# First loads as float32 through SyncE, gates of two groups taken weight tile by weight tile, and four output projections behind gates 14 to 16

## What was changed

The first x tiles and the weights of the first units are loaded by SyncE as float32 in five pieces into staging buffers, and VectorE casts all of them; the x tiles of group 1 go the same way. GpSimd's queue starts with the later loads, once the fourth piece has landed. TensorE waits for casts, chunk by chunk, and runs 16 dummy matmuls ahead (26 before) and three after chunks 1 and 3 (five after chunk 4 before). The gates of groups 0 and 1 alternate from gate 4 on, so that gate 14 is the last of group 0 and gate 15 the last of group 1. Projections 0 to 3 stood behind gates 11, 13, 14 and 15; now 0 stands behind gate 14, 1 and 2 behind 15, and 3 behind 16. There are as many projections among the gates as before.

```diff
-PIECES = [(0, 3), (3, 5), (5, 7), (7, 8)]
+PIECES = [(0, 2), (2, 4), (4, 6), (6, 7), (7, 8)]
...
-VORD = ([(0, 0), (0, 1), (1, 0), (1, 1)] + [(0, dt) for dt in range(2, 8)] + [(1, dt) for dt in range(2, 8)]
+VORD = ([(0, 0), (0, 1), (1, 0), (1, 1)] + [(g, dt) for dt in range(2, 8) for g in (0, 1)]
         + [(g, dt) for g in (2, 3, 4) for dt in range(8)])
-WO_AFTER = {11: 1, 13: 1, 14: 1, 15: 1, 17: 1, 19: 1, 21: 1, 23: 1, 25: 1, 27: 1, 29: 1, 31: 1, 35: 1, 39: 1}
+WO_AFTER = {14: 1, 15: 2, 16: 1, 18: 1, 20: 1, 21: 1, 23: 1, 25: 1, 27: 1, 29: 1, 31: 1, 35: 1, 39: 1}
...
         def sp_prog(e):
-            e.dma_start(out=xfirst[:].rearrange("p a b -> p (a b)"), in_=xT_d[:, 0:1536]).then_inc(sem("ld_xf"), 16)
+            for q, (k0, k1) in enumerate(PIECES):
+                e.dma_start(out=xfirst[:, k0:k1, :].rearrange("p a b -> p (a b)"), in_=xT_d[:, 512 * k0:512 * k1]).then_inc(sem("ld_first%d" % q), 16)
+                e.dma_start(out=wstage[:, k0:k1, :].rearrange("p a b -> p (a b)"), in_=wfirst_d[:, NK * 256 * k0:NK * 256 * k1]
+                            ).then_inc(sem("ld_first%d" % q), 16)
+            for q in range(2):
+                e.dma_start(out=xsecond[:, 4 * q:4 * q + 4, :].rearrange("p a b -> p (a b)"), in_=xT_d[:, 4096 + 2048 * q:6144 + 2048 * q]
+                            ).then_inc(sem("ld_xT1_%d" % q), 16)
...
         def pool_prog(e):
-            pool_first(e)
-            pool_second(e)
+            e.wait_ge(sem("ld_first3"), 32)
             pool_wup(e, 0, 3)
...
             for kc, j in steps:
-                if g == 0 and j == 0 and kc in [k0 for k0, k1 in PIECES]:
-                    e.wait_ge(sem("ld_first%d" % [k0 for k0, k1 in PIECES].index(kc)), 32 if kc else 16)
-                if g == 0 and j == 0 and kc < 3:
-                    e.wait_ge(sem("d_xf"), kc + 1)
-                if g == 1 and j == 0 and kc % 4 == 0:
-                    e.wait_ge(sem("ld_xT1_%d" % (kc // 4)), 16)
+                if j == 0:
+                    e.wait_ge(sem("d_x2" if g else "d_first"), kc + 1)
...
-                if g == 0 and j == NK - 1 and kc == 4:
-                    pe_awake(e, b + 1, 5, False)
+                if g == 0 and j == NK - 1 and kc in (1, 3):
+                    pe_awake(e, b + 1, 3, False)
...
         def pe_prog(e):
             e.wait_ge(sem("d_zero"), 1)
-            pe_awake(e, 7, 26, True)
+            pe_awake(e, 7, 16, True)
...
         def dve_prog(e):
...
-            e.wait_ge(sem("ld_xf"), 16)
-            for kc in range(3):
-                e.tensor_copy(out=hT[0][:, kc, :], in_=xfirst[:, kc, :]).then_inc(sem("d_xf"), 1)
-            for u in range(TABLE_U):
+            for q, (k0, k1) in enumerate(PIECES):
+                e.wait_ge(sem("ld_first%d" % q), 32)
+                for kc in range(k0, k1):
+                    e.tensor_copy(out=hT[0][:, kc, :], in_=xfirst[:, kc, :])
+                    e.tensor_copy(out=wfirst[:, kc, :, :, :].rearrange("p j b c -> p (j b c)"), in_=wstage[:, kc, :]).then_inc(sem("d_first"), 1)
+            for q in range(2):
+                e.wait_ge(sem("ld_xT1_%d" % q), 16)
+                for kc in range(4 * q, 4 * q + 4):
+                    e.tensor_copy(out=hT[1][:, kc, :], in_=xsecond[:, kc, :]).then_inc(sem("d_x2"), 1)
+                if q == 0:
+                    for u in range(NK):
+                        dve_unit(e, 0, u)
+            for u in range(NK, TABLE_U):
                 dve_unit(e, 0, u)
```

More of the change, by code:

```diff
@@ L359, in build_nc @@
         xr_f = [at(R0 + 4096 * (2 + i), "xr", [128, D], F32) for i in range(3)]
-        xfirst = at(W0, "xfirst", [128, 3, 512], F32)
+        xfirst = at(A0 + 45056, "xfirst", [128, 8, 512], F32)
+        wstage = at(A0 + 45056 + 16384, "wstage", [128, 8, NK * 256], F32)
+        xsecond = at(W0, "xsecond", [128, 8, 512], F32)
         w1a = at(A0, "w1a", [128, 8, 640], BF16)
@@ L658, in pool_wup @@
             e.dma_start(out=wup[(j + 2) % 6].rearrange("p a b c -> p (a b c)"), in_=wup_d[f][j]).then_inc(sem("ld_up%d" % (j % 6)), 16)
[L660 to L676, removed]
         def pool_wdn(e, f, j):
@@ L701, in pool_prog @@
                 if j == 6:
-                    e.wait_ge(sem("d_xf"), 3)
+                    e.wait_ge(sem("d_x2"), 8)
                 if j >= 6:
```

## The program it belongs to

```python
h = layer_norm(ALPHA*h + 0.5*swiglu(h, w_up1, w_down1), ln1)         # feed-forward 1
q, k, v, ..., gr, ga, gb = split(h @ w_in)
o_attn = window_attention(...)                                       # window of 128
o_ret, state = retention_chunks(...)
r = head_group_norm(o_ret) * silu(gr)
merged = sigmoid(ga) * (o_attn @ w_attn_out) + sigmoid(gb) * (r @ w_ret_out)
h = layer_norm(ALPHA*h + merged @ w_o, ln2)                          # gates, output projection
h = layer_norm(ALPHA*h + 0.5*swiglu(h, w_up2, w_down2), ln3)         # feed-forward 2
# D_MODEL 1024, D_FF 2816, float32 in and out; swiglu(x) = (silu(x@gate) * (x@up)) @ w_down
```

## Baseline

| | |
|---|---|
| measured, median of 3 | 1387.47 us |
| profiled execution, its own time | 1386.15 us |
| its span, slowest core | 1384.6 us |
| PE busy | 1361.5 us, 98% |
| DVE, ACT, POOL busy | 657.1, 342.3, 305.3 us |
| mean granted TensorE clock | 0.995 to 0.997 on all cores |
| PE waits named by the table of waits, six longest kinds | 2.4, 1.4, 1.4, 1.4, 0.9, 0.5 us |

### Its profile

One profiled execution on the slowest core, in us unless ns is written; L12 is line 12 of the kernel. 1 busy time (PEld: TensorE's weight loads), 2 busy tenths in 40 slices (PEclk: granted clock), 3 DMA queues, 4 the chain that ended last, 5 costly groups with the idle time before them and its releaser, 6 DMA issues.

```text
span 1384.6 us, 22287 instructions; the slowest of 8 cores (1381.3 to 1384.6 us)
## 1 busy us (share of the span) xinstructions
PE 1361.5 (98%) x8030; PEld 717.2 (52%) x8030; DVE 657.1 (47%) x1072; ACT 342.3 (25%) x860; POOL 305.3 (22%) x311
## 2 busy tenths in 40 slices
PE   8999999999999999999999999999999999999996
PEld 3565555555444444555544446746555555554443
DVE  1222222123655568888843867672232323246564
ACT  0211111111111166777721223221111111100000
POOL 2010000100211136666652332411000010001111
PEclk9999999999999999999999999999999999999998
DMA  9476632501499744444498534844635354223232
GB/s 155 83 116 104 116 70 46 99 31 29 144 199 194 173 96 84 90 86 95 92 160 165 138 92 137 172 93 77 126 82 115 86 114 87 61 81 124 107 107 77
DMA packets 133316, 148.86 MB, mean 108 GB/s; under 512 B 84856, under 2 KB 100664, under 8 KB 132536
## 3 DMA queue, kind: packets, MB, share of 16 engines
q0 software_dynamic: 16880, 53.65, 23.6%
q1 hardware_dynamic: 111656, 76.87, 22.9%
q10 hardware_dynamic: 4672, 16.91, 3.1%
HBM read 151.02 MB, written 33.16 MB: 133 GB/s over the span
## 4 chain that ended last, share of the span: by engine, by line
PE 91%; DMA 4%; DVE 2%; issue 1%; SPq 1%; POOL 1%; ACT 0%; DVEq 0%; POOLq 0%; ACTq 0%
PE ps L919 43%; PE ps L954 21%; PE ps L1048 4%; PE ps L1191 4%; DMA xm<-res 3%; PE ps L974 2%; PE ps L1132 2%; PE ps L1140 2%; PE ps L1062 2%; PE ps L1056 2%; DMA hT<-xT 1%; PE ps L1158 1%; PE ps L1163 1%; PE ps L892 1%; SPq L568 1%
## 5 line engine op out<-in xcount | busy, mean ns | idle before, releaser
L919 PE MATMUL ps<-hT,wup 128*128 128x512 bf16 (+2 forms) x3280 | 573.4, 338 | 0.0
L919 PEld LDWEIGHTS ps<-hT,wup 128*128 128x128 bf16 x3280 | 320.7, 98 | 251.9 <-issue 0.6
L1544 DVE TENSOR_TENSOR actT<-sg,ps 128x512 bf16<-128x512 f32 (+2 forms) x220 | 128.3, 584 | 455.5 <-ACT sg L1319 455.1
L954 PE MATMUL ps<-wdn,actT 128*128 128x512 bf16 x1364 | 295.1, 379 | 0.0
L1319 ACT ACTIVATE sg<-ps 128x512 f32<-128x512 f32 (+2 forms) x220 | 113.1, 515 | 510.1 <-PE ps L919 478.2
L954 PEld LDWEIGHTS ps<-wdn,actT 128*128 128x128 bf16 x1364 | 133.3, 98 | 160.5 <-issue 0.4
L689 POOL TENSOR_TENSOR mvt<-mvt,cst 128x1 f32<-128x1 f32 x51 | 59.8, 1172 | 509.1 <-DVE mvt L1574 502.7
L1563 DVE SCALAR_TENSOR_TENSOR xr<-ps,xr 128x1024 f32<-128x1024 f32 x31 | 38.0, 1224 | 105.5 <-PE ps L954 105.4
L808 POOL TENSOR_TENSOR mT<-ma,tb 128x512 bf16<-128x512 f32 (+2 forms) x40 | 54.0, 1353 | 73.7 <-DVE tb L1713 73.7
L1132 PE MATMUL ps<-hT,gw 128*128 128x512 bf16 (+2 forms) x312 | 60.5, 337 | 0.1
L1140 PE MATMUL ps<-hT,gw 128*128 128x512 bf16 (+2 forms) x312 | 60.5, 337 | 0.0
(11 more groups left out here) (200 smaller groups left out, 1312.0 us busy)
## 6 DMA issues: line engine op xcount, KB each, us to landing
wup<-f2u POOLq DMA_DIRECT2D x22, 512.0 KB, 6.9
wup<-f1u POOLq DMA_DIRECT2D x19, 512.0 KB, 8.1
xr<-xp SPq DMA_DIRECT2D x16, 512.0 KB, 4.3
res<-xr ACTq DMA_DIRECT2D x16, 512.0 KB, 4.0
xm<-res SPq DMA_DIRECT2D x16, 512.0 KB, 3.6
res<-xm ACTq DMA_DIRECT2D x16, 512.0 KB, 2.8
xr<-res SPq DMA_DIRECT2D x16, 512.0 KB, 3.5
yp<-xr SPq DMA_DIRECT2D x15, 512.0 KB, 2.7
```

The lines of the kernel that those rows point to most:

```text
L919: ins = e.matmul(ps[:, b + half, 0:n], lhsT=w_up(f, j, kc, half), rhs=hT[g][:, kc, :], start=(kc == 0), stop=(kc == 7))
L954: ins = e.matmul(ps[0:n, bank + dh, :], lhsT=actT[g][:, j, lc:lc + n], rhs=wdn[:, j, dh * 512:(dh + 1) * 512], start=(j == 0), stop=(j == ...
L1544: e.tensor_tensor(out=actT[g][:, j, :], in0=sg[u % 3][:, 0:n], in1=ps[:, 2 * pair_of(f, u) + 1, 0:n], op=ALU.mult).then_inc(sem("d_act"), 1)
```

## A guess before measuring

TensorE, busy 98% of the span, was taken as the bound, so only its idle moments count. From 1387.5 us, minus 1.5 at the start, plus 7.0 at the gates, gave 1393 us, range 1387 to 1399.

## On the chip

Slower: a run takes 1.0% more time than it did.

With the change the kernel takes 1400.8 us (1400.76 and 1400.80); before it took 1386.95 us (median of five runs). The ratio is 1.0102, 95% interval 1.0085 to 1.0118. Runs in which one die ran at a lower granted clock than the other (four of the six of the changed kernel here) are left out of all medians and ratios in this document. The ratio of each experiment is to runs of the kernel before taken beside it, whose medians were 1386.3 and 1387.2 us.

A forecast was written before the change was run, and what follows sets the result against it.

The forecast's parts named there:

- The first wait: Ahead of projection 0, which stands right behind gate 14: TensorE idles about 2.4 us for DVE's product and GpSimd's sum.
- The second wait: Behind gate 15: the second projection on a shared PSUM bank pair idles TensorE 5.0 us until DVE drains the first.
- The cost of the gates: Both idle stretches at gates 14 and 15 lie on the path: cost 7.4 us, less 0.4 us of waits that go.
- The start: Opening loads in large float32 pieces on an otherwise empty ring: TensorE reaches the second group earlier, 1.5 us gained.
- the rate: Float32 loads at the start: estimated at 300 GB/s, where the queues before read at 226 and 285 GB/s.
- the landing of group 1's tiles: At the start: group 1 starts about 2.2 us after 6.29 MB of float32 have landed, timed from the load rate.
- The stated way to a faster kernel: Loads near 390 GB/s, second group near 20.7 us, gates costing only 4 us: 1385 us; faster by over 0.2% had chance 0.10.

## Review

### Why the time is 1400.8 us and the prediction of 1393 us was too low

The forecast said slower by 5.5 us, 1393 us with a range of 1387 to 1399. The kernel became slower by 1.02%, about 14 us, and took 1400.8 us. The main cause is the new order of gates and output projections: put alone into the kernel before, it makes the kernel 0.77% slower (1397.6 us). The new start alone makes it 0.17% slower (1388.3 us). Of 1387 us these are 10.7 and 2.4 us; the forecast had a cost of 7.0 and a gain of 1.5. So two steps of it failed, by 3.7 and 3.9 us. Projections 0, 1 and 2 below are the first three output projections, and group 1 is the second group of 512 columns at the start.

- The first wait: group 0 (the first 512 columns) is complete only with gate 14, so projection 0 idles TensorE for about 2.4 us. Right. The profile after has 2.3 us, and with the old gate order and the new places the wait is gone.
- The second wait: two projections behind gate 15 share a bank pair, and the second waits 5.0 us for VectorE's drain. Right, 5.04 us in the profile. The norm, the memset and the copies stand ahead of the drain; with memset and copies moved one gate ahead the wait is 2.1 us, and the kernel takes 1396.8 us. What separate banks would do was not tried.
- The cost of the gates: 7.4 us, less 0.4 us of waits that go. This step failed: the sum counted the idle time and put what follows it at nothing. Behind the waits the granted clock averaged 0.67 and 0.56 over the two projections, and their 16 matmuls took 5.30 and 6.21 us instead of 3.62. That adds 1.7 + 2.6 us, and in this core, the slowest, the gates cost 11.4 us. With dummy matmuls in the gaps, the same projections ran 3.61 us each at clock 1.00, and the whole kernel took 1395.1 us with no real work put earlier. The matmuls run at one of two levels: start to start, 0.216 us (3.45/16) at the upper one, 2.4 GHz, and 0.43 us behind the waits at the lower one, 1.2 GHz. The Trainium skill, "TensorE: Matmul & The Clock Gate", section "What's actually happening", says that the default state is throttled and activity releases it. The trace agrees in the slow matmuls behind the gaps and in their absence with dummies. But three of the eight cores kept the upper level behind the wait of 2.3 us.
- The start: a gain of 1.5 us. This step failed too, and in sign. Two terms of it held: the rate was 290 GB/s (6.09 MB from 2 to 23 us) where the forecast had 300, an estimate above both rates that it read, and group 1 started 2.3 us after its first four tiles had landed, where 2.2 were forecast for four casts (1.43 us) and a product. The matmuls of the first group ended at 25.3 us, little earlier than before (25.6), since their last piece was cast only from 22.6 us on. What failed is the landing of group 1's tiles. It was taken from the total rate, and 6.29 MB at 290 GB/s from 2.3 us on are there at 24.0 us. A load completes in 16 parts in this trace. By that time half of them had arrived in this core, but the last one came at 26.6 us, after 7.05 MB in all had been moved. So TensorE idled 3.6 us instead of 1.4, and group 1 started 1.9 us later. The other term, again put at nothing, was the clock: the matmuls of group 1 ran partly at half of it and took 1.9 us more (12.38 us instead of 10.52; with dummy matmuls ahead of them 10.52 to 10.85 us in all cores). GpSimd's loads do not explain the late part, as their first packet moved at 25.3 us and they had moved 0.07 MB by 26.6. Why one part came so late stays open. Over all cores the start costs less, since it differs from core to core: 2.4 us by itself.
- The stated way to a faster kernel (loads near 390 GB/s, an earlier drain) was not met: the loads ran at 290 GB/s, and the drain started 6.9 us behind the product of gate 15, as in the kernel before.

Read in the one core of the profile, the start costs 3.8 us (1.9 + 1.9) and the gates 11.4 us (2.5 + 5.2 us idle, 1.7 + 2.6 us of slow matmuls, less 0.6 us of waits that went); its span grew by 14.7 us, from 1384.6 to 1399.3. In the measured times the two halves make 1.0077 and 1.0017, 0.94% or 13.0 us together, against 1.02% for the whole change.

### What to carry to other kernels

Where TensorE sets the end, count an idle stretch like those here (2.1 to 5.0 us) twice: once for itself, and once for the matmuls at half clock that may follow (1.7 to 2.6 us here in the slowest core); filling the gap with dummy matmuls tells the two parts apart. Before putting two jobs that share a PSUM bank pair behind each other, read in the drain engine's timeline what stands ahead of the drain. When a new order of producers makes a consumer's last input ready later, its place has to move back with it. And a load is there only with its last part: here that was 2.6 us behind what the total rate gives.

### What the runs showed that was not expected

- The length of a wait alone doesn't decide whether the clock falls. With the full change all eight cores waited 2.34 to 2.35 us ahead of projection 0; five then lost about 1.7 us at half clock, three nothing. With the gates alone three lost it and five did not. With the memset moved, all eight waited 2.14 us ahead of projection 2, and four lost about 1.7 us. With the products ahead of the casts, all eight idled 2.41 us ahead of group 1; in four the 48 matmuls took 12.04 to 12.21 us, in the other four they ran at full clock. Behind the wait of 5.0 us every core lost time, in all three kernels that had it. What decides in the shorter waits stays open.
- The opening differs from core to core, and the slowest core is the metric: in the run of the new start alone the first unit behind the two groups started between 37.45 and 41.40 us.
